# Two orderings inside the first block's attention: ScalarE's turned probabilities ahead of its exponentials, and the differential heads' norm in fewer pieces

## The edit

ScalarE's copy of step i-3 now comes ahead of the exponentials of step i in each pass from 2 on. In pass 16 ScalarE makes the squares ahead of the plain copy. VectorE waits for the squares alone before the sums, makes the root directly behind the sums in pass 16, and applies the gains in pass 17, one pass earlier, with the wait for the plain copy moved there.

```diff
                 for i in range(STEPS_EARLY, len(steps) + TURN_LAG + 1):
-                    if i < len(steps):
-                        pair_exp(steps[i], i)
                     if 0 <= i - TURN_LAG < len(steps):
                         j = i - TURN_LAG
...
                         nc.scalar.activation(probT[:, j % 2, 0:width], tr[:, j % 2, 0:width], ACT.Copy)\
                             .then_inc(sem["pt_evac"], 1)
+                    if i < len(steps):
+                        pair_exp(steps[i], i)
...
                     if i == DF_LAST + 5:
                         act.wait_ge(sem["o_done"], n["o_done"] + DF_LAST + 1)
+                        nc.scalar.activation(h[:, 0, 512:1024], acc[:, 1, :], ACT.Square).then_inc(sem["od_taken"], 1)
                         nc.scalar.activation(h[:, 0, 0:512], acc[:, 1, :], ACT.Copy).then_inc(sem["od_taken"], 1)
-                        nc.scalar.activation(h[:, 0, 512:1024], acc[:, 1, :], ACT.Square).then_inc(sem["od_taken"], 1)
...
                 def diff_sums():
-                    dve.wait_ge(sem["od_taken"], n["od_taken"] + 2)
+                    dve.wait_ge(sem["od_taken"], n["od_taken"] + 1)
...
                 def diff_gain():
+                    dve.wait_ge(sem["od_taken"], n["od_taken"] + 2)
...
                     if i == DF_LAST + 5:
                         diff_sums()
+                        diff_root()
                     if i == DF_LAST + 6:
-                        diff_root()
-                    if i == DF_LAST + 7:
                         diff_gain()
```

## What the kernel has to compute

```python
for l in range(DEPTH):                       # 2
    proj = rms_norm(x, pre_mix_norm[l]) @ w_in[l]
    a_out = neighbourhood_attention(...)     # 4 heads
    b_out = diff_attention(...)              # 4 heads: (softmax(s1) - lam * softmax(s2)) @ v
    b_out = rms_norm(b_out, diff_subln[l]) * (1.0 - lambda_init)
    c_out = gqa_attention(...)               # 4 heads
    d_out = mla_attention(...)               # 4 heads
    mix = jnp.concatenate([a_out, b_out, c_out, d_out], -1) @ w_o[l]
    x = x + rms_norm(mix, post_mix_norm[l])
    x = x + rms_norm(gated_ffn(x), post_ffn_norm[l])
return second_block(x, ...)                  # 4 layers
```

## Where the time went without the edit

| what | value |
|---|---|
| time, median of 3 (lowest, highest) | 1929.09 us (1927.16, 1929.18) |
| the profiled execution: time, span | 1927.42 us, 1925.6 us |
| busy TensorE / VectorE / ScalarE | 1860.7 / 1131.3 / 924.9 us |
| granted TensorE clock, mean | 0.996 |

### One profiled run, no edit

How to read it: one execution, slowest core, us unless ns; L and a number is a source line. 1 busy time by engine, 2 the same in 40 slices (tenths; PEclk the granted TensorE clock), 3 DMA queues, 4 the chain that set the end, 5 groups by cost and what they waited for, 6 DMA issues and landing times. The chain is left out here.

```text
span 1925.6 us, 29304 instructions
## 1 busy us (share of the span) xinstructions
PE 1860.7 (97%) x11660; PEld 1627.5 (85%) x11660; DVE 1131.3 (59%) x1639; ACT 924.9 (48%) x1276; POOL 180.6 (9%) x221
## 2 busy tenths in 40 slices
PE   7989999998999999899999999999999999999998
PEld 6768999776899978699998789998689998779997
DVE  6566555767655578754445564446765446775443
ACT  5564343556434447644444554435245344565342
POOL 1400000060000030001000001003401002000010
PEclk9999999999999999999999999999999999999999
DMA  7504555650365556145555326554625554524551
GB/s 250 187 23 148 174 191 188 183 176 23 120 196 196 183 192 198 45 141 209 174 193 200 131 89 218 175 200 171 201 88 180 199 188 162 189 89 175 197 194 67
DMA packets 185357, 313.10 MB, mean 163 GB/s; under 512 B 17853, under 2 KB 68595, under 8 KB 185267
## 3 DMA queue, kind: packets, MB, share of 16 engines
q1 hardware_dynamic: 182595, 304.24, 46.6%
q0 software_dynamic: 1376, 4.38, 0.9%
q10 hardware_dynamic: 1296, 3.24, 0.5%
HBM read 309.90 MB, written 1.94 MB: 162 GB/s over the span
## 5 line engine op out<-in xcount | busy, mean ns | idle before, releaser
L1481 DVE TENSOR_TENSOR w_lo<-raw,w_hi 128x2048 fp32r<-128x2048 f32 (+2 forms) x290 | 654.0, 2286 | 293.3 <-ACT w_hi L1000 290.4
L1000 ACT ACTIVATE w_hi<-raw 128x2048 fp32r<-128x2048 f32 (+2 forms) x290 | 533.6, 1877 | 108.4 <-PE tr L2063 59.8
L2061 PE MATMUL acc<-w_hi,hT_hi 128*128 128x512 f32 (+3 forms) x688 | 267.3, 389 | 10.2 <-DVE w_lo L1481 3.9
L2063 PE MATMUL acc<-w_hi,hT_lo 128*128 128x512 f32 (+3 forms) x688 | 263.6, 383 | 0.0
L2062 PE MATMUL acc<-w_lo,hT_hi 128*128 128x512 f32 (+3 forms) x688 | 263.3, 383 | 0.0
L2061 PE MATMUL acc<-w_hi,aux_hi 128*128 128x512 f32 x608 | 237.1, 390 | 0.0
L2062 PE MATMUL acc<-w_lo,aux_hi 128*128 128x512 f32 x608 | 237.1, 390 | 0.0
L2063 PE MATMUL acc<-w_hi,aux_lo 128*128 128x512 f32 x608 | 236.5, 389 | 0.0
L2061 PE MATMUL up<-hT_hi,w_hi 128*128 128x256 f32 x768 | 217.7, 283 | 0.6 <-DVE w_lo L1481 0.6
L2061 PE MATMUL tr<-hT_hi,w_hi 128*128 128x256 f32 x768 | 217.3, 283 | 0.0
L2062 PE MATMUL tr<-hT_lo,w_hi 128*128 128x256 f32 x768 | 217.3, 283 | 0.0
(11 more groups left out here) (368 smaller groups left out, 2766.7 us busy)
## 6 DMA issues: line engine op xcount, KB each, us to landing
raw<-in_mlp_w_up SPq DMA_DIRECT2D x64, 1024.0 KB, 6.5
raw<-in_mlp_w_down SPq DMA_DIRECT2D x64, 1024.0 KB, 5.4
raw<-in_ffn_w_gate_up SPq DMA_DIRECT2D x88, 512.0 KB, 4.7
raw<-in_ffn_w_down SPq DMA_DIRECT2D x22, 1024.0 KB, 5.1
raw<-in_w_in SPq DMA_DIRECT2D x16, 1024.0 KB, 8.5
raw<-in_sb_w_in SPq DMA_DIRECT2D x12, 1024.0 KB, 5.1
raw<-in_moba_w_in SPq DMA_DIRECT2D x12, 1024.0 KB, 5.1
raw<-in_w_o SPq DMA_DIRECT2D x8, 1024.0 KB, 6.6
```

The lines of the kernel that those rows point to most:

```text
L1000: nc.scalar.activation(w_hi[:, p0.slot, 0:p0.floats], raw[:, p0.slot, 0:p0.floats], ACT.Copy)\
L1481: nc.vector.tensor_tensor(w_lo[:, p0.slot, 0:m], raw[:, p0.slot, 0:m], f32(w_hi[:, p0.slot, 0:m]), ALU.subtract).then_inc(sem["lo_ready"], 1)
L2061: nc.tensor.matmul(dst, hi, whi, start=first, stop=False)
L2063: return nc.tensor.matmul(dst, lo, whi, start=False, stop=last)
```

## Expected

No engine bounds alone, VectorE almost never idle in differential steps; gain from waits only: 0.7 + 0.9, some 1.6 us a layer, 3.2 us in two, 2.8 us taken: 1926.3 us, range 1923.0 to 1929.8.

## Timing with the edit

New time over old: 0.9963, so close to no change.

The changed kernel took 1921.99 us (median; 1917.23 to 1923.92), the kernel before 1928.87 us beside it. The ratio is 0.9963, 95% interval 0.9955 to 0.9972: faster by 0.37%, 6.9 us. The profiled execution took 1920.84 us, with a span of 1919.0 us against 1925.6 us.

A forecast was written before the change was run, and what follows sets the result against it.

The forecast's parts named there:

- the copies' term: Grouped-query steps: with the copy first, VectorE's 0.34 us idle goes, at two to three places, 0.7 us a layer.
- The norm's term: VectorE's 1.82 us wait before the sums: squares end about 0.9 us earlier, 0.9 us carried over a layer.
- the root's length is only shifted: Root, about 1.8 us, moves ahead of step 17's maxima; exponentials come later, the product awaited 1.61 us no longer behind them.
- TensorE's 1.61 us of idle time: TensorE's wait for a product near step 17: this 1.61 us turns largely into a wait for the next scores.
- The strongest way to the other side: Every exponential waits for a turn awaiting VectorE; 0.15 us in each of 18 passes, about 1934 us; slower: chance 0.11.
- the projection behind should pass on most: Projection behind the attention: bound by TensorE, passes on most of the 3.2 us, so 2.8 us is taken.

## Looking back

### Why the direction was right and the size wrong

**The main cause.** The gain in time comes from ScalarE's order of copies and exponentials: with the copies put ahead of the exponentials and the norm left as it was, the kernel took 1922.05 us (ratio 0.9967, 0.9956 to 0.9978), the full change 1921.99 us (0.9963, 0.9955 to 0.9972). In a layer that order shortens the attention's way from the scores of pass 2 to the product of step 16 from 42.05 to 38.75 us; the full change reaches 38.33 us.

**The step that failed: the size of the copies' term, 0.7 us a layer.** The prediction read the copy of one grouped-query step, found VectorE idle for 0.34 us behind it, and counted two to three such places. From pass 2 of the pipeline to pass 16, where the copies act alone, the changed kernel takes 2.38 us less; from there to the product of step 16 it takes 1.34 us less, where the prediction had 0.9 for the norm. With the copies alone first the whole way is 3.30 us shorter. By VectorE's first maxima of each pass, the parts of these 3.30 us are:
- 0.67 us in pass 4, which the prediction never looked at. TensorE there turned two further tiles, each into a bank that a copy had to free first, that of step 0 and that of step 1; these copies stood behind exponentials. With the wide copies alone first, the one of step 1 among them, 0.42 us came of it. From the maxima of pass 4 to those of pass 5 it was 4.16 us and is 3.49. The copy of step 1, the second tile and the maxima of pass 5, first in the kernel before, then in the changed one:

```profile
89.88 0.57 ACT L1276 ACTIVATE probT<-tr 128x512 f32<-128x512 f32 x1
90.50 0.66 PE L2202 MATMUL tr<-both,proj 128*128 128x128 f32 x4 [0.19 <-ACT probT L1276]
92.23 0.42 DVE L1724 CUSTOM_DVE_ANT_0 prob<-acc,region 128x256 f32<-128x256 f32 x1 [2.66 <-PE acc L2179]
```

```profile
87.49 0.59 ACT L1274 ACTIVATE probT<-tr 128x512 f32<-128x512 f32 x1
89.47 0.60 PE L2202 MATMUL tr<-both,proj 128*128 128x128 f32 x4
91.14 0.43 DVE L1724 CUSTOM_DVE_ANT_0 prob<-acc,region 128x256 f32<-128x256 f32 x1 [1.99 <-PE acc L2179]
```

- 0.43, 0.43 and 0.50 us behind the three wide copies of steps 3, 6 and 9. The profile's idle time showed 0.34, 0.34 and 0.41. The rest is that VectorE's operations overlap by 0.09 us when one follows straight on another (in the changed kernel one of 0.35 us starts at 95.93 us, the next at 96.19): an idle time in brackets leaves out the overlap that was lost. The honest measure is the distance between the same operation in two passes, 1.84 against 1.41 us.
- 0.35 us in passes 14 and 15, with no idle time in brackets at all.
- 0.9 us from pass 16 on. The copy of step 13 no longer delays the norm's squares (0.43 us; the prediction had counted this with the norm). And the copy of step 16 no longer stands ahead of the high part of the turned norm on ScalarE, from which VectorE makes the low part that the product of step 16 awaits (0.48 us).

**What the prediction did not see is that it was a loop.** Scores, maxima, exponentials, copy, product, and then the scores two passes on: TensorE's list puts those scores behind that product. With the copy behind the exponentials of the same pass, all of these stood in one row. Two partial orders show it. With only the four wide copies (of the grouped-query steps) ahead, the way from the maxima of pass 2 to those of pass 16 shrank by 0.81 us, with only the other sixteen by 0.34, with all by 2.38. A wait taken away at one copy returned at the next one that still stood behind exponentials: with the four ahead, TensorE waited 0.38 us for the following narrow copy, and VectorE's next pass took 2.04 us instead of 1.87; with the sixteen ahead, it waited 0.63 us for the wide copy of step 3, where it had waited 0.26. With all ahead, from the maxima of pass 5 to those of pass 16 VectorE shows no idle time, and its passes take 1.41, 1.87 and 1.77 us, its own work (2.08 in pass 15, where it also makes a low part).

The Trainium skill, page "Perfetto Trace Analysis", section "Optimization Strategy", says to look for the gaps on the engine that limits and to make what they wait for start sooner or end faster. The traces agree as far as they go: the three gaps of 0.34 to 0.41 us behind wide copies point at the cause, but they make up only about a third of the 3.30 us. Two longer gaps on VectorE shrank without closing, of 2.66 us in pass 5 by 0.67 and of 1.82 us before the norm's sums by 0.42.

**The norm's term: right at the sums, not seen in the time.** The prediction said that VectorE's wait of 1.82 us before the sums would shrink by 0.9 us. It fell to 0.91: 0.42 us of that came with the copies alone (1.40 us left), the rest with the squares first, and of this rest 0.42 us reached the product of step 16. With the norm's edits alone the kernel took 1928.53 us (ratio 0.9999, 0.9990 to 1.0007), and the way to that product grew by 1.01 us. So the step that the root's length is only shifted did not hold there: 1.83 us ahead of the maxima of pass 17 delayed those exponentials and the copy behind them, and TensorE's wait for that copy grew from 1.61 to 2.96 us. Behind it TensorE ran at a granted clock of 0.50, its products taking 1.12 us instead of 0.66 and the scores of pass 19 2.08 us instead of 1.13. I estimate from these rows that the lower clock made the loss: the two differences, 0.46 and 0.95 us, are more than the 1.01 us. The norm's edits alone at the full clock were not run. That in the full change TensorE's 1.61 us of idle time would turn into a wait for the next scores came true: those now wait 1.61 us.

**The strongest way to the other side** was that copies first would delay every exponential and, through them, VectorE. It did not happen: ScalarE's idle time before the copies rose from 4.9 to 8.5 us in the two layers, as these now wait for turns, but that before all these exponentials fell from 25.2 to 16.0 us: they still wait for maxima, and the maxima come sooner.

**What the prediction passed on without a look: the end of the attention.** It said that the projection behind should pass on most. The stretch from the product of step 16 to the projection takes 3.69 us at a granted clock of 1.00 and 5.1 to 5.2 us at 0.67. TensorE waits 2.29 us before it in the changed kernel, and in the profiled execution both layers then ran it at the lower clock; before, one of the two did. With 1.99 us of matmuls that nothing reads put into that wait, the stretch took 3.69 and 3.70 us, the two layers 3.1 us less, and the kernel 1918.18 us (ratio 0.9951, 0.9938 to 0.9965). So a part of the gain was lost again at the end of the attention. How large that part is in the mean is not shown: one execution of each kernel was profiled, and the rest of the program differed by 3.0 us between the two.

The Trainium skill, page "TensorE: Matmul & The Clock Gate", Part 1, says that TensorE's clock is gated to half, 1.2 instead of 2.4 GHz, by how busy it has been. The rows agree: in the changed kernel a group of turns takes 0.66 us ahead of the wait of 2.29 us and 1.12 us behind it, at a granted clock of 0.50.

**What stays open.** Whether the norm's 0.42 us a layer would be seen in the time with the clock held up was not tried. Nor does a run show why the clock fell behind a wait of about 1.5 us in one layer of the kernel before and not in the other.

### What to carry to other kernels

In a software pipeline over three engines, look at each engine's list for an operation that is ready early and stands behind one that waits: a copy whose input has long landed belongs ahead of exponentials that await the newest maxima. Change such an order at all steps: here the wait moved to the next step that kept the old one. Measure a pass by the distance between the same operation in two passes, since idle times name only the last wait and leave out lost overlap. After a change that leaves one long wait on TensorE, look at the granted clock behind it.

### What was not expected of the hardware

- Nine matmuls of ones, 128 x 128 by 256 columns in f32, took 4.15 us, and four took 1.99 us: the profile counts two for each, so one costs about 0.46 to 0.5 us, twice what was reckoned. The kernel before had the figure already: three of them take 1.46 us in pass 4.
- A wait of 2.29 us on TensorE cost 1.4 to 1.5 us behind it in granted clock, more than half of its own length again. The length of the wait alone does not tell: in the kernel before, waits of 1.50 and 1.74 us left the clock up in the first layer, and one of 1.51 us in the second brought it down. With the copies alone the same stretch took 5.54 us in one layer (clock 0.57) and 4.01 us in the other (0.91).
